# Mixer pieces laid out anew over the up steps, recurrence scratch in a residual buffer, six projection weight buffers

**Trace summary.** One profiled execution on the slowest core, in us unless ns is written; L12 is line 12 of the kernel. 1 busy time (PEld: TensorE's weight loads), 2 busy tenths in 40 slices (PEclk: granted clock), 3 DMA queues, 4 the chain that ended last, 5 costly groups with the idle time before them and its releaser, 6 DMA issues.

```text
span 4038.4 us, 60168 instructions; the slowest of 8 cores (3999.2 to 4038.4 us)
## 1 busy us (share of the span) xinstructions
PE 3251.2 (81%) x18736; PEld 1416.0 (35%) x18736; DVE 2170.1 (54%) x3602; ACT 1931.9 (48%) x3032; POOL 707.2 (18%) x1794
## 2 busy tenths in 40 slices
PE   2687888878888887887878788887878878788876
PEld 1233333333333333333333333333333333333332
DVE  5455463666546455466555546457564655546442
ACT  2446363544636446373553636447363553626342
POOL 1121211211112121111211112121221211112110
PEclk8788998889898998988988898998989989899988
DMA  4366865848567575865857567575775857666584
GB/s 103 51 96 94 157 105 105 151 72 150 99 126 132 96 145 92 156 102 83 155 96 141 99 125 132 94 145 89 129 124 90 155 99 142 100 112 104 90 159 101
DMA packets 179524, 464.08 MB, mean 115 GB/s; under 512 B 33488, under 2 KB 35344, under 8 KB 177168
## 3 DMA queue, kind: packets, MB, share of 16 engines
q0 software_dynamic: 142560, 387.44, 59.0%
q1 hardware_dynamic: 36656, 72.79, 5.8%
HBM read 811.90 MB, written 35.65 MB: 210 GB/s over the span
## 4 chain that ended last, share of the span: by engine, by line
PE 50%; ACT 14%; DVE 13%; DMA 12%; issue 9%; POOL 1%; DVEq 0%; ACTq 0%; POOLq 0%; SPq 0%
PE ps L305 50%; DMA wdn<-w_down 5%; ACT L632 4%; DMA wct<-w_in 4%; ACT cv L632 3%; DVE AM L1004 2%; DMA upw<-w_up 2%; DVE cv L1004 2%; ACT Aa L632 1%; ACT Vb L632 1%; DVE U L1004 1%; ACT us L898 1%; ACT AM L632 1%; DMA wct<-w_out 1%; DVE XC L1004 1%
## 5 line engine op out<-in xcount | busy, mean ns | idle before, releaser
L305 PE MATMUL ps<-AF,upw 128*128 128x512 bf16 x5632 | 1398.5, 405 | 117.0 <-DMA upw<-w_up 82.9
L305 PE MATMUL ps<-AM,wct 128*128 128x512 bf16 (+1 forms) x2944 | 757.2, 417 | 220.7 <-DVE Gi L996 68.8
L305 PEld LDWEIGHTS ps<-AF,upw 128*128 128x128 bf16 x5632 | 563.4, 103 | 873.8 <-issue 321.2
L1004 DVE SCALAR_TENSOR_TENSOR cv<-us,pl,cv 128x512 f32<-128x512 f32 x704 | 528.6, 751 | 472.3 <-ACT cv L632 418.3
L305 PE MATMUL ps<-interm,wdn 128*128 128x512 bf16 x2816 | 664.4, 396 | 92.8 <-DMA wdn<-w_down 70.1
L305 PEld LDWEIGHTS ps<-AM,wct 128*128 128x128 bf16 (+1 forms) x2944 | 303.2, 105 | 658.2 <-issue 385.4
L996 DVE TENSOR_TENSOR xb<-xb,ps 128x512 f32<-128x512 f32 x256 | 175.8, 688 | 590.0 <-PE ps L305 589.8
L898 ACT COPY us<-ps 128x512 f32<-128x512 f32 x352 | 203.4, 578 | 514.2 <-PE ps L305 488.5
L632 ACT ACT_TABLE_LOAD x300 | 384.9, 1283 | 126.5 <-PE ps L305 108.2
L305 PEld LDWEIGHTS ps<-interm,wdn 128*128 128x128 bf16 x2816 | 281.9, 101 | 463.1 <-issue 164.2
L996 DVE TENSOR_TENSOR interm<-cv,ps 128x512 bf16<-128x512 f32 x352 | 241.5, 686 | 281.2 <-PE ps L305 168.7
(11 more groups left out here) (222 smaller groups left out, 2912.7 us busy)
## 6 DMA issues: line engine op xcount, KB each, us to landing
upw<-w_up POOLq DMA_DIRECT2D x352, 512.0 KB, 6.5
wdn<-w_down POOLq DMA_DIRECT2D x128, 704.0 KB, 8.0
wct<-w_in POOLq DMA_DIRECT2D x224, 256.0 KB, 8.7
wct<-w_out POOLq DMA_DIRECT2D x128, 256.0 KB, 5.0
xs<-xb SPq DMA_DIRECT2D x13, 2048.0 KB, 24.8
xb<-xs SPq DMA_DIRECT2D x13, 2048.0 KB, 18.3
wv<-w_v POOLq DMA_DIRECT2D x16, 1024.0 KB, 8.4
xb<-x SPq DMA_DIRECT2D x4, 2048.0 KB, 27.9
```

The costliest lines, as they stand in the source:

```text
L305: return e.matmul(out, lhsT=lhsT, rhs=rhs, start=start, stop=stop, **kw)
L1004: return e.scalar_tensor_tensor(out=out, in0=in0, scalar=scalar, in1=in1, op0=op0, op1=op1)
```

**Starting point.**

- time, median of 3 runs: 4037.24 us (4021.66 to 4263.21)
- the profiled execution: time, span of its slowest core: 4039.93 us, 4038.4 us
- spans of the 8 cores: 3999.2 to 4038.4 us
- TensorE (PE) busy: 3251.2 us, 81%
- VectorE (DVE) / ScalarE (ACT) busy: 2170.1 us, 54% / 1931.9 us, 48%
- ACT table loads: 300, 384.9 us
- HBM read / written: 811.90 MB / 35.65 MB
- chain that ended last: PE 50%, ACT 14%, DVE 13%, DMA 12%, issue 9%

**Task.**

```python
D_MODEL, BATCH, SEQ, DEPTH, D_FF = 1024, 8, 2048, 4, 2816
for l in range(DEPTH):
    h = rmsnorm(x, attn_norm[l])
    q, k, v, g, gk_low, s5_u, rg_x, rg_gate = jnp.split(h @ w_in[l], splits, axis=-1)
    y_gla = gla_mixer(q, k, v, g, gk_low, ...)      # chunks of 64, state carried
    y_s5 = rmsnorm(s5_mixer(s5_u, ...), s5_norm[l])  # complex diagonal scan, GLU
    y_rg = rmsnorm(rglru_mixer(rg_x, rg_gate, ...), rg_norm[l])  # conv, gates, scan
    x = x + jnp.concatenate([y_gla, y_s5, y_rg], axis=-1) @ w_out[l]
    h = rmsnorm(x, mlp_norm[l])
    up, gv = jnp.split(h @ w_up[l], 2, axis=-1)
    x = x + (jax.nn.gelu(causal_dwconv(up, ...)) * gv) @ w_down[l]
return rmsnorm(x, final_norm)
```

**Patch.** The scratch of the RG-LRU (`T1`, `T2`, `Aa`) and of the gates `g` moves into the residual buffer that is free until the next mixer block is loaded; each half `k` has its own scratch there. So the next block is loaded in the middle of a pass instead of at the end of an earlier one, and the first writer waits for the store of the block that was there. With the room left, the weights of the input and output projections have six buffers instead of four, and `xcb` has two halves. The mixer's pieces are placed at other steps: tiles of the input projection that were issued in pairs go one before and one after the second up projection, the gate tile `gl` comes early, the two halves of the RG-LRU run side by side, the attention's gates come before the S5 output, and all eight output projections go into the tail. Blocks 12 and 13 are reloaded for the final norm.

```diff
+NWC = 6
-    wct = [A_("wct%d" % i, [128, 8, 128], BF16) for i in range(4)]
+    wct = [A_("wct%d" % i, [128, 8, 128], BF16) for i in range(NWC)]
+    T1 = lambda m, k: xb[(m + 1) % 3][:, k, :]
+    T2 = lambda m, k: xb[(m + 1) % 3][:, 2 + k, :]
+    Aa = lambda m, k: xb[(m + 1) % 3][:, 4 + k, :]
+    TG = lambda m, i: xb[(m + 1) % 3][:, 6 + i % 2, :]
...
     # TensorE: mix_mid stands between the two up projections, mix_end behind them
-        def mix_step(m, j):
-            if j == 2:
-                s5_h(m)
-            for c in IN_AT.get(j, ()):
-                in_tile(m, c)
-            if j == 3:
-                rg_gates(m, 0)
-            elif j == 6:
-                s5_y(m)
-            elif j == 8:
-                rg_gates(m, 1)
-            elif j == 9:
-                s5_glu(m)
-            elif j == 11:
-                ga_gk(m)
-            elif j == 12:
-                mix_norm_sums(m)
-            elif j == 14:
-                ga_tr(m)
-                ga_scores(m, 0)
-            elif j == 15:
-                ga_kv(m, 0)
...
-            elif j == 18:
-                ga_scores(m, 1)
-                ga_kv(m, 1)
...
-            elif j == 21:
-                out_tile(m, 0)
-                out_tile(m, 1)
+        def mix_mid(m, j):
+            if j == 0: in_tiles(m, 'u0')
+            elif j == 1: in_tiles(m, 'x0')
+            elif j == 2: s5_h(m)
+            elif j == 4: rg_gates(m, 0); in_tiles(m, 'q0')
+            elif j == 5: rg_gates(m, 1); in_tiles(m, 'k0')
+            elif j == 6: ga_gk(m); in_tiles(m, 'v1')
+            elif j == 7: in_tiles(m, 'v3'); s5_y(m)
+            elif j == 8: in_tiles(m, 'g1')
+            elif j == 9: in_tiles(m, 'g2')
+            elif j == 10: in_tiles(m, 'g3'); s5_glu(m)
+            elif j == 13: ga_scores(m, 0); ga_kv(m, 0)
+            elif j == 15: ga_out(m, 0)
+            elif j == 16: ga_ss(m, 0)
+            elif j == 19: ga_out(m, 1)
+            elif j == 20: ga_ss(m, 1)
+        def mix_end(m, j):
+            if j == 0: in_tiles(m, 'u1')
+            elif j == 1: in_tiles(m, 'x1')
+            elif j == 3: in_tiles(m, 'r0', 'r1', 'gl')
+            elif j == 4: in_tiles(m, 'q1')
+            elif j == 5: in_tiles(m, 'k1', 'v0')
+            elif j == 6: in_tiles(m, 'v2')
+            elif j == 7: in_tiles(m, 'g0')
+            elif j == 11: ga_tr(m)
+            elif j == 12: mix_norm_sums(m)
+            elif j == 17: ga_scores(m, 1); ga_kv(m, 1)
...
     # TensorE, VectorE: the output projections in the tail
-                for t in (2, 3, 4) if i == 0 else (5, 6, 7):
+                for t in range(4 * i, 4 * i + 4):
...
     # ScalarE: first write of the scratch
+            if k == 0 and m >= 2:
+                e.wait_ge(st_l.h, st_l.after(st_cnt(m - 2)))
...
     # VectorE, pieces by step (before, after)
-  2 conv 0, s5_rot        4 q1, rg_in 0, conv 1     5 s5_unrot, k1    6 rg_scan 0, v1
-  7 s5_y, v3              9 g2, g3, s5_gl           10 rg_in 1, rg_scan 1
-  11 ga_scan   12 ga_mid  13 s5_n, rg_n, ga_qk      14 ga_kt, ga_mask 0    15 ga_u 0
-  17 ga_fin 0  18 ga_mask 1, ga_u 1   20 ga_fin 1   21 out_add 0, 1
+  1 x1, conv 0            2 s5_rot (ahead of the taps)    4 q1, conv 1    5 k1, s5_unrot
+  7 v3, rg_in, ga_scan    8 g0, s5_y, ga_mid              10 g2, ga_qk, rg_scan 0
+  11 g3, rg_scan 1, s5_gl   12 ga_kt   13 ga_mask 0, s5_n, rg_n   14 ga_u 0
+  17 ga_fin 0  18 ga_mask 1, ga_u 1   21 ga_fin 1
...
     # SyncE: load of the next block's residual
-                if s + 3 < NBLK:
-                    e.wait_ge(st_l.h, st_l.after(st_cnt(s)))
-                    src = xv if s + 3 < NBB else sv
-                    e.dma_start(out=xb[s % 3][:], in_=src[:, :, tk(s + 3)]).then_inc(x_l[s % 3].h, 16)
+            b = (m + 1) % 3
+            e.wait_ge(rg_dve.h, rg_dve.end(m))
+            e.wait_ge(rg_pool.h, rg_pool.end(m))
+            e.wait_ge(ip_dve.h, ip_dve.end(m))
+            if m + 1 < NBLK:
+                e.dma_start(out=xb[b][:], in_=(xv if m + 1 < NBB else sv)[:, :, tk(m + 1)]).then_inc(x_l[b].h, 16)
```

More of the change, by code:

```diff
@@ L139, in build_program @@
     XC = A_("XC", [128, 2, TB], F32)
[L140 to L144, removed]
+    xcb0 = (cur[0] + 31) // 32 * 32
+    xcb = A_("xcb", [128, 2, TB], BF16)
+    xcbf, _ = alloc("xcbf", [128, TB], F32, at=xcb0)
+    gkl = A_("gkl", [128, TB], BF16)
     l0 = cur[0]
@@ L265, in build_program @@
     x_l = [Loads(sem("x_l%d" % i)) for i in range(3)]
-    wct_l = [Loads(sem("wct_l%d" % i)) for i in range(4)]
+    wct_l = [Loads(sem("wct_l%d" % i)) for i in range(NWC)]
     up_l = [Loads(sem("up_l%d" % i)) for i in range(3)]
@@ L410, in mix_norm_sums @@
         def mix_norm_sums(m):
+            for n in ('g2', 'g3'):
+                e.wait_ge(ip_dve.h, ip_dve.at(m, n))
             for kk in range(2):
@@ L485, in out_tile, with in_tiles @@
             for k in K8:
-                ins = mm(ps[:, 4 + i % 4, :], wct[w % 4][:, k, :], AM[:, k, :], k == 0, k == 7)
+                ins = mm(ps[:, 4 + i % 4, :], wct[w % NWC][:, k, :], AM[:, k, :], k == 0, k == 7)
             op_pe.did(ins, m, i)
-        def mix_step(m, j):
-            if j == 2:
+        def in_tiles(m, *names):
+            for n in names:
+                in_tile(m, INT.index(n))
+        def mix_mid(m, j):
+            if j == 0:
+                in_tiles(m, 'u0')
+            elif j == 1:
+                in_tiles(m, 'x0')
+            elif j == 2:
                 s5_h(m)
-            for c in IN_AT.get(j, ()):
-                in_tile(m, c)
-            if j == 3:
+            elif j == 4:
                 rg_gates(m, 0)
+                in_tiles(m, 'q0')
+            elif j == 5:
+                rg_gates(m, 1)
+                in_tiles(m, 'k0')
             elif j == 6:
+                ga_gk(m)
+                in_tiles(m, 'v1')
+            elif j == 7:
+                in_tiles(m, 'v3')
                 s5_y(m)
             elif j == 8:
-                rg_gates(m, 1)
+                in_tiles(m, 'g1')
             elif j == 9:
+                in_tiles(m, 'g2')
+            elif j == 10:
+                in_tiles(m, 'g3')
                 s5_glu(m)
-            elif j == 11:
-                ga_gk(m)
-            elif j == 12:
-                mix_norm_sums(m)
-            elif j == 14:
-                ga_tr(m)
+            elif j == 13:
                 ga_scores(m, 0)
+                ga_kv(m, 0)
             elif j == 15:
-                ga_kv(m, 0)
+                ga_out(m, 0)
             elif j == 16:
-                ga_out(m, 0)
-            elif j == 17:
                 ga_ss(m, 0)
-            elif j == 18:
-                ga_scores(m, 1)
-                ga_kv(m, 1)
             elif j == 19:
@@ L521, in mix_step @@
                 ga_ss(m, 1)
-            elif j == 21:
-                out_tile(m, 0)
-                out_tile(m, 1)
+        def mix_end(m, j):
+            if j == 0:
+                in_tiles(m, 'u1')
+            elif j == 1:
+                in_tiles(m, 'x1')
+            elif j == 3:
+                in_tiles(m, 'r0', 'r1', 'gl')
+            elif j == 4:
+                in_tiles(m, 'q1')
+            elif j == 5:
+                in_tiles(m, 'k1', 'v0')
+            elif j == 6:
+                in_tiles(m, 'v2')
+            elif j == 7:
+                in_tiles(m, 'g0')
+            elif j == 11:
+                ga_tr(m)
+            elif j == 12:
+                mix_norm_sums(m)
+            elif j == 17:
+                ga_scores(m, 1)
+                ga_kv(m, 1)
         def setup_kt(l):
@@ L616, in tensor_program @@
                 if m is not None:
-                    mix_step(m, j)
+                    mix_mid(m, j)
                 if s >= 0:
                     up(s, j, 1)
-                if s == NBLK - 1 and j in (2, 6, 16):
-                    n = (2, 6, 16).index(j)
-                    norm_sum(NFQ + n, AM)
+                if m is not None:
+                    mix_end(m, j)
+                if s == NBLK - 1 and j in (2, 8, 14):
+                    norm_sum(NFQ + (2, 8, 14).index(j), AM)
             for i in K8:
@@ L659, in nf_sq @@
             f = NF_ORDER[n]
-            q = NFQ + n
+            b = NF_BUF[n]
             if n == 0:
                 e.wait_ge(op_pe.h, op_pe.end(NBLK - 1))
+            else:
+                e.wait_ge(nm_pe.h, nm_pe.at(NFQ + n - 1, 's'))
+            if n in (0, 3):
                 e.wait_ge(fd_dve.h, fd_dve.end(f))
             else:
[L665 to L675, removed]
+                e.wait_ge(x_l[b].h, x_l[b].after(xload_cnt(NBLK - 4 + n) + 1))
+            norm_sq(NFQ + n, xb[b], AM)
         def ev(m, n):
@@ L722, in rg_decay @@
+        def rg_decay(m):
             l = m // NBB
[L723 to L732, removed]
+            for k in range(2):
+                e.wait_ge(rg_act.h, rg_act.at(m, ('tr', k)))
```

(176 more changed lines are left out.)

147 lines of the change are left out of this document (69 added, 78 removed).

**Outcome.** Run time went up by 1.6%.

The changed kernel took 4090.4 and 4090.9 us, the kernel before 4019.9 to 4037.2 us; executions that were over 1% longer because the cores of a die (four of the eight) ran at a lower clock are left out here and below (with them the medians are 4235.0 and 4029.5 us). The ratio of the changed kernel to the one before is 1.016, with a 95% interval of 1.0103 to 1.0217: slower by 1.0 to 2.2%, not faster.

The account below looks back on a forecast made before the run. TensorE was taken to set the end, with waits for mixer pieces placed too close behind their feeders. 245 us of waits removed, less 40 us at the gates and some 60 us for weights, net 145 us: 3890 us, between 3780 and 4030.

Parts of the forecast that it names:

- 245 us of gains: Sum of the TensorE waits for mixer pieces that the new layout was to take away, over five kinds of wait.
- that of the second gates: RG-LRU gates at step 5 wait for the convolution started after q1's eviction: 2.5 us a pass, 40 us in all.
- 60 us for weights: Part of the gain reappearing as waits for weights, since DMA, busy two thirds of the stretch, must bring the bytes faster.
- the chain of states: TensorE waited 75.3 us for it; with its products half a step earlier, 25 us were to go.
- the wait for the attention's last product: First output projections waited 60.8 us for it; placed behind the first down projection, 50 us were to go.
- the transposes of k: They waited 109.8 us behind exponential and product in neighbouring steps; gates five steps earlier were to take 85 us off.
- the wait for input projection weights: Six weight buffers and the residual load moved from the start of a pass were to take 40 of 53.3 us.
- A wait of 68.8 us: Taken as the S5 output's wait on TensorE; another half step of distance was to take 45 us off.
- The way to the other side: Scratch waits for the old residual's store, crowded steps 8 to 11 delay evictions: 8 us more a pass, ending at 4050 us.

**Why the prediction was wrong.**

I predicted 3890 us; 4090 us were measured, a ratio of 1.016 to the kernel before. Main cause: the new layout removed about 240 us of waits that it aimed at, and made TensorE wait longer in other places, three of which decide the outcome. GpSimd issued the loads of down weights behind four projection loads in each tail (their wait rose by 59 us). The attention's score products stood too near behind the VectorE and ScalarE operations that empty their banks (114 us more). The second RG-LRU gates needed a convolution that VectorE starts only after the eviction of q1, a tile of the input projection (52 us more). With these three reordered, and all else of the change kept, the kernel took 3855.6 us, a ratio of 0.957 to the kernel before instead of 1.016.

The step that failed is the list of new waits. Against 245 us of gains the forecast charged 40 us for one new wait, that of the second gates, and 60 us for weights. The gates' wait measured 51.7 us. For the score products the sum had no term: they moved forward together with the products of the chain of states, which I had down as a gain of 25 us. Their wait rose from 33.7 to 147.4 us. The second pair, at step 17, stands behind the VectorE operation of that same step which empties its bank (80.8 us), the first, at step 13, mostly behind two ScalarE evictions (65.3 us). Nor had it a term for the first down tile's wait for the last product of the up steps, which rose from 18.0 to 74.5 us, because the two output projections that had stood between had left for the tail; that cancels what the wait for the attention's last product gave back. With two output projections put back into the last up step the two waits changed places, and the kernel was no faster (ratio 1.0227).

The gains were sized well in sum, in part by luck. Measured on the slowest cores, the transposes of k waited 44.2 us instead of 110.2 (66 us off, 85 forecast), since a ScalarE eviction now holds them for 40.4; the wait for the attention's last product fell from 60.8 to 4.4 (56 off, 50 forecast); the wait for input projection weights, 53.3 us, went whole (40 forecast), and with four weight buffers in place of six 22.8 us of waits for projection weights came back. A wait of 68.8 us that I had put down to the S5 output fell to 4.0 (65 off, 45 forecast), but it was never the output's, whose matmuls had waited 0.0 us: input projections of step 3 had waited for VectorE to empty their bank in the S5 rotation. They now come behind the second up projection, and the rotation ahead of the taps; no run separates the two. The chain of states gained nothing: 75.3 us before, 83.4 after, where I had 25 us off. In all that is about 232 us off.

The 60 us that I let reappear as waits for weights came, 59 us at the down weights (70.1 to 129.4), but not for the reason given, so that the size was luck. I blamed the DMA engines' throughput; with only the order of the loads on GpSimd's stream changed, that wait fell to 74.3 us and the kernel to a ratio of 1.002, while the up weights' wait rose by just 11 us. The order of issue was the limit: in the tail looked at, the load of a buffer that was free from 2137.2 us on left at 2145.5, 8 us late, behind loads that were themselves waiting. The Trainium skill states on its page "DMA: Bandwidth & Descriptors", in the section on the anatomy of one DMA, that DMA engines do not wait on semaphores, and that any such wait is served on the issuing sequencer before dispatch. The trace agrees, with those 8 us on GpSimd's stream.

The way to the other side that I gave, the scratch waiting for the store and crowded steps 8 to 11 that cost 8 us more a pass, was not it. (Over 16 passes 8 us are 128 us, which would have ended at about 4020 us and not at the 4050 that I wrote.) ScalarE's list of waits has none for the store of the residual, and what shows of crowding is small: the gate tiles' evictions held TensorE for 22.5 us in all. Late products held the up projections for 30.2 us (10.2 before), most of the difference in step 3, behind the S5 rotation: a part of the rotation's wait came back there.

The sum had no term for TensorE's clock. Windows of the changed kernel, TensorE alone (length, busy time and matmuls, granted clock, DMA), first a stretch with one short wait, then one behind waits of 2.70 and 3.89 us:

```profile
2038.00:2050.00 12.00, 10.81 (x50) 1.00 0.65 113
2056.00:2066.00 10.00, 6.97 (x19) 0.61 0.90 147
```

And a group of 16 up matmuls in each, by the timeline:

```profile
2038.17 3.62 PE L309 MATMUL ps<-AF,upw 128*128 128x512 bf16 x16
...
2058.85 6.07 PE L309 MATMUL ps<-AF,upw 128*128 128x512 bf16 x16 [3.89 <-DMA upw<-w_up]
```

In the first stretch the clock stays at its higher level of 2.4 GHz and 16 up matmuls take 3.62 us; in the second the mean of the two levels is 0.61, mostly the lower one of 1.2 GHz, and 16 take 6.07 us. So here a long wait is paid for a second time. The Trainium skill describes it on the page "TensorE: Matmul & The Clock Gate", section "HAM oscillation": waits for data throttle the clock, and the next matmuls start slow; the two windows agree, with 1.00 and 0.61. From before to after this was the smaller part of the loss: by the median of the six cores of each trace that hold all matmuls, busy time rose by 14 us (3222 to 3236) and idle time by 54. When the three causes were removed, the slowest core became 235 us faster, 81 us of it busy time, as its granted clock rose from 0.900 to 0.923.

**What to carry to other kernels.**

When pieces are moved on several in-order engines, list for every moved piece both what feeds it and what must empty its bank, and ask how far behind them it now stands; a piece moved half a step forward for slack can land right behind an operation of its own step. Look at the issuing engine too: a load into a free buffer queued behind loads that still wait is a late load. A change that loses a little may hold a large gain: here three reorderings of a few lines turned 1.6% slower into 4.3% faster. And look up which instruction a wait stands ahead of before planning to remove it: the wait that I took for the S5 output's was an input projection's.

**What was not expected of the hardware.**

Reorderings that took about 150 us of waits off the slowest core also made the same 18736 matmuls 81 us shorter, as the mean granted clock rose from 0.90 to 0.92. The reverse was seen as well: with two output projections put back into the last up step, idle time hardly changed (834 us by the median of the six cores with all matmuls, 838 in the changed kernel), but the same matmuls took 44 us longer (75 us on the slowest core, at a clock of 0.882). So the total of the waits does not by itself set the mean clock; what else does stays open.
